# A two-layer hybrid backbone on 8 cores: modulation blocks inside the recurrence, weight buffers set out by use, an output projection with its inputs issued sooner, and a last tile on a shorter path

## The chip, the cores and the metric

One Trainium2 chip; the program runs on all 8 of its cores, each on its own share of the batch, with no exchange between them. The metric is the device time in microseconds of the slowest core. Engine names in the rows: PE (matmul), PEld (its weight loads), DVE (vector), ACT (scalar), POOL (GpSimd), SP (sync, which here only issues DMAs).

## The reference, cut to what matters

Each core takes two context sequences of 256 tokens and one latent sequence of 1024: 1536 tokens of width 1024, 12 tiles of 128.

```python
def even_layer(x, cond, h0f, h0b, p):
    shift, scale, gate = adaln(cond, p["ada_w"], p["ada_b"])   # silu(cond) @ w + b, 3 x 1024
    h = x * (1 + scale) + shift
    proj = h @ p["w_in"]
    ya, hf, hb = ssd_mixer(proj[..., :A_IN], h0f, h0b, p)      # conv of 4, two chunked scans, gated RMS norm
    yb = conformer_conv_mixer(proj[..., A_IN:], p)             # GLU, conv of 31, LayerNorm, swish, gate
    y = jnp.concatenate([ya, yb], axis=-1) @ p["w_out"]
    x = layer_norm(ALPHA * x + gate * y, p["ln_g"], p["ln_b"])
    return x, hf, hb

def odd_layer(x, cond, p):
    shift, scale, gate = adaln(cond, p["ada_w"], p["ada_b"])
    h = x * (1 + scale) + shift
    y = chunk_gmlp_mixer(h @ p["w_in"], p) @ p["w_out"]        # LayerNorm of v, 128 x 128 mixing, gate
    return layer_norm(ALPHA * x + gate * y, p["ln_g"], p["ln_b"])
```

## The kernel before, in words

Each engine has a program of its own, written out by hand. A name is raised by the writer (`up`) and waited for by the reader (`of`); what stands behind a waiting instruction on its engine waits too.

**Setup and conv phase.** Four blocks `ada(0, 0..3)` give shift and scale of layer 0. Tokens are transposed into `hT` in three blocks `tb` of 512. The conformer branch runs in rounds `ct` 0 to 9: `branch_tile(ct, tb)` (L394, three outputs of 8 matmuls) for channel tile ct, and two rounds later `convolve` (L418) and `sums` (L429, L431, the LayerNorm's statistics). The conv input u goes through DRAM (`uD`) to be laid out anew, and its result goes to `cD`. The conv's Toeplitz matrices `T2` are made on POOL by `taps(ct)` (L1415) from the table `wtab`. Behind rounds 2 to 8 stands one modulation block each: `ada(L, blk)` is a 1024 x 512 slice of the layer's adaLN matrix. Blocks 0 to 3 are shift and scale (L362, 32 matmuls of 2 columns), 4 and 5 the gates (L405, 8 of 512 columns).

**Weights.** Three slots of 1 MB (`wslot`) take every weight of layer 0 and the `ug` weights of layer 1. Load i goes to slot i % 3, in one list; each load waits for the last use of load i - 3. POOL issues them (L1408).

**Recurrence.** One loop over n from -13 to 51 is in every engine's program, with a = n // 12 + 1 and st = n % 12. In group a the steps prepare head group a: raw projections (`raw`, L496), the four-tap conv (`conv4`, L507 and L510), transposes (`tokens`, L521, copied by DVE in L1196), the z gate (`gate_z`, L529), while the chunks n = 0 to 47 scan group a - 1 (L539 to L588). Group a = 0 has no chunks: here the branch is finished. `spread_stats` (L488) spreads the statistics over the partitions, and for each ct SP loads `cD` back to one of three buffers `cv3`, DVE scales it (`branch_scale`, L1177), POOL adds (`branch_add`, L1422), ACT takes the silu (L805, L806) into the single buffer `sil`, DVE gates (`branch_gate`, L1185), and SP stores to `ltD`, the left-hand side of the output projection. `ada(1, 5)` stands in step 1. SP also brings the exponent rows of each block of four chunks, 16 small loads (`rows_in`, L1615 and L1616).

**Output projection and layer 1.** For each token tile c: SP loads `ltt` (`lhs_in`) and the residual `xt`; PE makes two outputs of 16 matmuls (`out_tile`, L660) on banks 0 to 2; DVE adds the residual (L1313, L1315) and takes statistics; ACT normalizes; POOL applies the norm's weights (L1569, L1571); PE transposes and projects v (`v_tile`, L680) with the weights `wv`, three of whose four loads POOL issues once `yo(3, 2)`, the last scan output, is there. Then the `ug` phase (L713) and a second output projection, whose tile 11 ends the program.

## Time and profile before

| | |
|---|---|
| median of 3 runs | 1338.31 us (1336.5 to 1339.9) |
| the profiled execution | 1339.02 us |
| its span on the slowest core (core 3) | 1337.4 us |
| spans of the 8 cores | 1319.1 to 1337.4 us |
| granted clock, mean | 0.888 on core 3 |
| PE, DVE, POOL, ACT busy | 76%, 51%, 36%, 36% |
| DMA of a core | 128.35 MB in 100733 packets, mean 96 GB/s |

The time of an execution is the span of its slowest core and a little around it. Busy shares are means over stages with different limits, so the stages have to be read apart.

### The profile page before, as it was taken

The page shows a single profiled execution, that of the slowest core. Times are in us where ns is not written, and L with a number is a line of the kernel's source. Part 1 is how long each engine was busy: PE and PEld are TensorE (multiplying, and loading weights), DVE is VectorE, ACT ScalarE, POOL GpSimd, SP SyncE. Part 2 cuts the span into 40 slices and gives each one's busy share as a digit, 9 for nine tenths or more (in the row PEclk, how much of TensorE's full clock was granted, in tenths as well). Part 3 has the DMA queues.
Part 4 walks back from the last instruction along what each step waited for, and adds up shares of the span by engine and source line. Part 5 has one row for each costly group of instructions (what it writes and reads, how often), then busy time and mean ns, then how long its engine had stood idle before and what let it go on. Part 6 is the DMA issues. An engine that isn't in the chain of part 4 may idle for free.

```text
span 1337.4 us, 18508 instructions; the slowest of 8 cores (1319.1 to 1337.4 us)
## 1 busy us (share of the span) xinstructions
PE 1016.9 (76%) x5747; PEld 493.7 (37%) x5747; DVE 679.2 (51%) x1025; ACT 476.6 (36%) x794; POOL 481.2 (36%) x412
## 2 busy tenths in 40 slices
PE   0577888967436787777777663698888899999994
PEld 0343444544112332333333221244344444444442
DVE  4343457432426544544554575265555655555675
ACT  2122333333245555456456543033334311111222
POOL 1018355353237346336423454142223000000475
PEclk9988999988578998898798755799999999999998
DMA  9958866797242210210202053942215953331242
GB/s 178 204 191 113 142 115 142 132 172 163 67 110 70 42 26 17 49 26 18 52 17 41 25 89 109 230 161 94 81 60 108 227 75 48 48 48 16 71 150 110
DMA packets 100733, 128.35 MB, mean 96 GB/s; under 512 B 42040, under 2 KB 83384, under 8 KB 96544
## 3 DMA queue, kind: packets, MB, share of 16 engines
q0 software_dynamic: 36032, 48.21, 24.5%
q1 hardware_dynamic: 64608, 78.98, 19.1%
q8 instruction: 50, 0.82, 0.3%
q14 instruction: 43, 0.35, 0.1%
HBM read 140.19 MB, written 35.18 MB: 131 GB/s over the span
## 4 chain that ended last, share of the span: by engine, by line
PE 53%; DVE 13%; DMA 10%; issue 10%; ACT 8%; POOL 4%; SPq 1%; DVEq 0%; POOLq 0%; ACTq 0%
PE ps L713 13%; PE ps L660 9%; PE ps L496 7%; PE ps L394 6%; PE ps L680 3%; PE ps L529 3%; DMA arena<-ada 3%; POOL arena L1415 2%; DMA arena<-cD 2%; DMA arena<-ltD 2%; DMA arena<-wxbc 2%; PE ps L556 2%; ACT ps L845 2%; PE ps L510 2%; PE ps L382 1%
## 5 line engine op out<-in xcount | busy, mean ns | idle before, releaser
L660 PE MATMUL ps<-arena 128*128 128x512 bf16 x768 | 176.1, 389 | 17.5 <-DMA arena<-ltD 17.5
L713 PE MATMUL ps<-arena 128*128 128x512 bf16 x768 | 175.2, 381 | 3.5 <-DVE arena L1373 3.5
L394 PE MATMUL ps<-arena 128*128 128x512 bf16 x576 | 134.6, 390 | 13.7 <-DVE arena L1106 8.6
L1569 POOL TENSOR_TENSOR arena<-arena 128x1024 f32<-128x1024 f32 x24 | 56.4, 2350 | 199.5 <-ACT arena L942 199.5
L496 PE MATMUL ps<-arena 128*128 128x512 bf16 x384 | 102.1, 425 | 33.3 <-DVE arena L1196 23.9
L1242 DVE SCALAR_TENSOR_TENSOR arena<-ps,arena 128x512 bf16<-128x512 f32 x96 | 61.9, 685 | 126.3 <-ACT ps L845 113.4
L660 PEld LDWEIGHTS ps<-arena 128*128 128x128 bf16 x768 | 76.6, 100 | 116.0 <-issue 29.0
L1415 POOL TENSOR_TENSOR arena<-arena 128x640 bf16<-128x640 f32 x64 | 84.5, 1372 | 81.3 <-PE ps L418 81.3
L713 PEld LDWEIGHTS ps<-arena 128*128 128x128 bf16 x768 | 72.9, 98 | 84.8 <-issue 5.8
L1495 POOL TENSOR_TENSOR arena<-arena 128x512 bf16<-128x512 bf16 x48 | 51.2, 1066 | 142.2 <-PE ps L588 136.1
L680 PE MATMUL ps<-arena 128*128 128x512 bf16 x384 | 89.1, 385 | 17.2 <-ACT arena L957 17.2
L1106 DVE SCALAR_TENSOR_TENSOR arena<-arena,ps 128x256 bf16<-128x256 f32 (+1 forms) x32 | 57.2, 1881 | 87.2 <-ACT arena L765 79.9
L394 PEld LDWEIGHTS ps<-arena 128*128 128x128 bf16 x576 | 56.4, 100 | 86.3 <-issue 26.3
L978 ACT ACTIVATE arena<-ps 128x512 f32<-128x512 f32 x48 | 28.8, 600 | 144.4 <-PE ps L713 144.4
L529 PE MATMUL ps<-arena 128*128 128x512 bf16 x192 | 60.2, 482 | 16.7 <-DVE arena L1196 16.7
L496 PEld LDWEIGHTS ps<-arena 128*128 128x128 bf16 x384 | 40.1, 107 | 86.8 <-issue 54.4
L1381 DVE TENSOR_TENSOR arena<-ps,arena 128x512 f32<-128x512 f32 x48 | 33.3, 693 | 71.1 <-PE ps L713 65.7
L1486 POOL TENSOR_TENSOR arena<-arena 128x256 bf16<-128x256 bf16 x88 | 57.4, 675 | 32.7 <-PE ps L539 32.6
L933 ACT ACTIVATE arena<-arena 128x1 f32<-128x1 f32 x24 | 7.1, 294 | 168.9 <-DVE arena L1323 168.9
L1313 DVE TENSOR_TENSOR arena<-ps,arena 128x512 f32<-128x512 f32 x48 | 33.2, 692 | 66.3 <-PE ps L660 39.4
L1408 POOL DMA_DIRECT2D arena<-wug x16 | 14.1, 882 | 143.3 <-PE ps L704 121.3
L845 ACT ACTIVATE ps<-ps 128x512 f32<-128x512 f32 x96 | 51.8, 579 | 32.5 <-PE ps L556 32.2
(192 smaller groups left out, 1751.7 us busy)
## 6 DMA issues: line engine op xcount, KB each, us to landing
arena<-ada POOLq DMA_DIRECT2D x12, 1024.0 KB, 13.3
arena<-xin SPq DMA_DIRECT2D x16, 512.0 KB, 9.7
arena<-wout POOLq DMA_DIRECT2D x8, 1024.0 KB, 11.9
arena<-wug POOLq DMA_DIRECT2D x16, 512.0 KB, 6.8
cD<-arena SPq DMA_DIRECT2D x8, 784.0 KB, 6.1
arena<-cD SPq DMA_DIRECT2D x8, 784.0 KB, 5.1
arena<-wbr POOLq DMA_DIRECT2D x8, 768.0 KB, 15.4
arena<-ltD SPq DMA_DIRECT2D x12, 512.0 KB, 4.9
```

Of the source, the lines that this page charges most:

```text
L394: m = e.matmul(b, w[:, k, j * 128:(j + 1) * 128], hT[:, k, tb * 512:(tb + 1) * 512], start=(k == 0), stop=(k == 7))
L496: m = e.matmul(b, S1[:, k, jt * 128:(jt + 1) * 128], hT[:, k, tb * 512:(tb + 1) * 512], start=(k == 0), stop=(k == 7))
L529: m = e.matmul(b, S2[:, k, j * 128:(j + 1) * 128], hT[:, k, tb * 512:(tb + 1) * 512], start=(k == 0), stop=(k == 7))
L660: m = e.matmul(b, V[:, c, kt, :] if L_ else ltt[c % 3][:, kt, :], w[:, k, :], start=(kt == 0), stop=(kt == 15))
L680: m = e.matmul(b, hT[:, k, c * 128:(c + 1) * 128], wv[vb][:, k, :], start=(k == 0), stop=(k == 7))
L713: m = e.matmul(b, w[:, k, (1 - j) * 128:(2 - j) * 128], hT[:, k, tb * 512:(tb + 1) * 512], start=(k == 0), stop=(k == 7))
L845: e.activation(b, b, AF.Exp).then_inc(*up("act_scan", "L", g, d, i))
L1106: a = e.scalar_tensor_tensor(u[:, :, o:o + w // 8].rearrange("p q j -> p j q"), bA2[i % 2][:, so:so + w].rearrange("p (j q) -> p j q", q=8 ...
L1242: e.scalar_tensor_tensor(MT[d][i % 2], ps[bank_of[("ex", g, d, i)]].rearrange("p (r i) -> p r i", r=4), 1.0, CBm[d][:, q * 128:(q + 1) * 1 ...
L1415: e.tensor_tensor(T2[ct % 2][:, g, :].rearrange("p (w c) -> p w c", c=16), wtab[:, ct * 8 + g, :].unsqueeze(2).broadcast_to([128, 40, 16]) ...
L1486: t = e.tensor_tensor(v464(xdd[k % 2][:, i, :]), v464(sets[g % 2]["x_tok"][:, c, :]), bc_p(wdd[:, c, hsl]), ALU.mult)
L1569: e.tensor_tensor(xt[c % 3], xh[c % 3], lnp["lng"], ALU.mult).then_inc(*up("pool_ln", "lnout_g", L_, c))
```

## The change

Four things are done.

1. **Modulation blocks.** The seven blocks `ada` of rounds 2 to 8 and the one of step 1 now stand in the recurrence, at the steps of the table `ADA`: both gates of both layers in group 0, shift and scale of layer 1 in group 1. The bias of the gates is loaded in halves, when it is needed.
2. **Buffers by use.** Each load names its slot: S1 in slot 0, S2 in slot 1, `ada` in slot 2; the three blocks of `out0` take slots 0, 1 and 2 in turn. The branch gets four buffers `cv4` for three `cv3`. Taps 0 and 1 are made right after the first branch loads, once `wtab` and the first two token blocks allow it; `wtab` is loaded sooner, the loads of krow and wdt come behind two more branch loads.
3. **Output projection.** SP issues the first three left-hand tiles at n = 46, and the last statistics of the scan (`block_squares(3, 2)`) stand behind the first output tile, in bank 3. The loads of `wv` also wait for the second residual tile. The left-hand exponent rows of two chunks come in one DMA: 12 loads a block in place of 16.
4. **The last tile** of layer 1 is normalized on DVE alone (ACT gives only the rstd), and stored in two halves.

```diff
-        cv3 = [A.f32(8 * NC).rearrange("p (g j) -> p g j", g=8)] + cv2
+        cv4 = [A.f32(8 * NC).rearrange("p (g j) -> p g j", g=8)]
...
+        cv4 += [A.f32(8 * NC).rearrange("p (g j) -> p g j", g=8)] + cv2
...
         for blk in range(4):
-            loads.append((("ada", 0, blk), [(kn(ada_d[0][blk], 8), 0)]))
-        ADA = [(0, 4), (0, 5)] + [(1, blk) for blk in range(6)]
...
+            loads.append((("ada", 0, blk), [(kn(ada_d[0][blk], 8), 0)], blk % 3))
+        for ct in range(8):
+            loads.append((("branch", ct), [(kn(wbr_d[ct], 8), 0)], (ct + 1) % 3))
+
+        ADA = {(0, 1): (0, 4), (0, 4): (0, 5), (0, 6): (1, 4), (0, 8): (1, 5), (1, 1): (1, 0), (1, 4): (1, 1), (1, 7): (1, 2), (1, 10): (1, 3)}
+        for L_, blk in ADA.values():
+            loads.append((("ada", L_, blk), [(kn(ada_d[L_][blk], 8), 0)], 2))
         for g in range(4):
-            loads.append((("S1", g), [(kn(wxbc_d[g], 8), 0)]))
-            loads.append((("S2", g), [(kn(wz_d[g], 8), 0)]))
+            loads.append((("S1", g), [(kn(wxbc_d[g], 8), 0)], 0))
+            loads.append((("S2", g), [(kn(wz_d[g], 8), 0)], 1))
...
@@ tensor @@
-                if 2 <= ct < 9:
-                    ada(*ADA[ct - 2])
...
             def block_squares(g, blk):
                 e.wait_ge(*of("sq", g, blk))
-                b = ring((0, 1), "ssq", g, blk)
+                b = bank(3, "ssq", g, blk) if (g, blk) == (3, 2) else ring((0, 1), "ssq", g, blk)
...
-            for n in range(-13, 52):
+            for n in range(-13, 49):
...
                 if 0 <= a < 4 and st in (8, 9, 10):
                     gate_z(a, (0, 2, 1)[st - 8])
+                if (a, st) in ADA:
+                    ada(*ADA[(a, st)])
...
                     out_tile(0, c, (0, 1, 2))
+                if c == 0:
+                    block_squares(3, 2)
...
@@ vector: the last tile @@
+            e.scalar_tensor_tensor(y, x, v[:, 0:1], lnp["lng"], ALU.subtract, ALU.mult).then_inc(*up("dve_out", "centred"))
+            e.wait_ge(*of("centred"))
+            e.wait_ge(*of("lrstd", 1, 11))
+            for nh in range(2):
+                sl = slice(nh * 512, (nh + 1) * 512)
+                e.scalar_tensor_tensor(x[:, sl], y[:, sl], v[:, 2:3], lnp["lnb"][:, sl], ALU.mult, ALU.add).then_inc(*up("dve_out", "lnhalf", nh))
...
@@ gpsimd @@
+            load("branch", 2)
+            e.wait_ge(*of("wtab"))
+            e.wait_ge(*of("xT", 0, 7))
+            taps(0)
+            e.wait_ge(*of("xT", 1, 7))
+            e.wait_ge(*of("xs", 4))
+            taps(1)
+            load("branch", 3)
+            load("branch", 4)
...
+            for ct in range(2, 8):
+                e.wait_ge(*of("conv", (ct - 2) * 4 + 3))
+                load(*("branch", ct + 3) if ct < 5 else (("S1", 0), ("S2", 0), ("ada", 0, 4))[ct - 5])
+                taps(ct)
...
+                if 0 <= a < 4 and st == 7:
+                    load(*("S1", a + 1) if a < 3 else ("out0", 0, 0))
+                elif 0 <= a < 4 and st == 11:
+                    load(*("S2", a + 1) if a < 3 else ("out0", 0, 1))
+                if (a, st - 1) in ADA and (a, st - 1) != (1, 10):
+                    load("ada", *later[(a, st - 1)])
...
             e.wait_ge(*of("yo", 3, 2, 1))
+            e.wait_ge(*of("xt", 0, 1))
             for vb in range(1, 4):
...
@@ sync @@
+                if n == 46:
+                    for c in range(3):
+                        lhs_in(c)
...
                     ct = st - 4
-                    if ct + 3 < 8:
+                    if ct + 4 < 8:
                         e.wait_ge(*of("bsilu", ct))
```

In the warm-up of the recurrence, PE's rows from the first raw tiles on (L496, now L494, raw tiles; L488, now L486, the spreading; L405 a block of gates; L507, L510, now L505, L508, the four-tap conv; L521, now L519, the transposes). Before:

```order
L496 MATMUL ps<-arena 128x512 x24
L488 MATMUL ps<-arena 128x196 x16
L405 MATMUL ps<-arena 2x512 x8
L496 MATMUL ps<-arena 128x512 x24
L507 MATMUL ps<-arena 128x256 x8
L510 MATMUL ps<-arena 128x512 x8
L507 MATMUL ps<-arena 128x256 x8
L510 MATMUL ps<-arena 128x512 x8
L521 MATMUL ps<-arena 128x128 x12
L496 MATMUL ps<-arena 128x512 x16
L521 MATMUL ps<-arena 128x128 x12
```

The same place with the change:

```order
L494 MATMUL ps<-arena 128x512 x24
L486 MATMUL ps<-arena 128x196 x16
L494 MATMUL ps<-arena 128x512 x16
L405 MATMUL ps<-arena 2x512 x8
L494 MATMUL ps<-arena 128x512 x8
L505 MATMUL ps<-arena 128x256 x8
L508 MATMUL ps<-arena 128x512 x8
L505 MATMUL ps<-arena 128x256 x8
L508 MATMUL ps<-arena 128x512 x8
L519 MATMUL ps<-arena 128x128 x12
L494 MATMUL ps<-arena 128x512 x16
L405 MATMUL ps<-arena 2x512 x8
```

The gate block of step 1 is another one and stands behind the raw tiles of its step, and a second one stands in step 4.

POOL's rows at the same time (`TENSOR_TENSOR` of 1568 columns is `branch_add`, wxbc an S1 block, wz an S2 block). Before:

```order
L1422 TENSOR_TENSOR arena<-arena 128x1568
L1408 DMA arena<-wxbc 128x4096
L1422 TENSOR_TENSOR arena<-arena 128x1568 x6
L1408 DMA arena<-wz 128x8x256
L1422 TENSOR_TENSOR arena<-arena 128x1568
```

With the change:

```order
L1435 TENSOR_TENSOR arena<-arena 128x1568 x2
L1423 DMA arena<-ada 128x4096
L1435 TENSOR_TENSOR arena<-arena 128x1568 x3
L1423 DMA arena<-ada 128x4096
L1435 TENSOR_TENSOR arena<-arena 128x1568 x2
L1423 DMA arena<-wxbc 128x4096
L1423 DMA arena<-ada 128x4096
L1435 TENSOR_TENSOR arena<-arena 128x1568
```

Three loads of modulation blocks now stand between the additions, the last of them behind the S1 block.

SP's rows at the beginning of the output projection (gD the gates, rows the norm's weights, `ltD<-arena` the stores of the scan's last blocks, `arena<-ltD` the left-hand tiles, xin the residual). Before:

```order
L1695 DMA arena<-gD 128x2048
L1697 DMA arena<-rows 128x1024 x2
L1683 DMA ltD<-arena 128x4x128 x6
L1708 DMA arena<-ltD 128x2048
L1716 DMA arena<-xin 128x1024
L1708 DMA arena<-ltD 128x2048
L1716 DMA arena<-xin 128x1024
```

With the change:

```order
L1733 DMA arena<-gD 128x2048
L1735 DMA arena<-rows 128x1024 x2
L1721 DMA ltD<-arena 128x4x128 x2
L1692 DMA arena<-ltD 128x2048 x3
L1721 DMA ltD<-arena 128x4x128 x4
L1744 DMA arena<-xin 128x1024 x3
```

The three left-hand tiles are issued ahead of four of the six stores.

## Rows read from the trace of the kernel before

**Rows 1.** Windows of core 3: engines' busy us, granted clock, DMA share, GB/s

```profile
305.00:422.00 117.00, 63.29 (x282) 29.84 (x283) 42.80 (x55) 44.62 (x49) 46.70 (x26) 0.75 0.42 101
760.00:856.00 96.00, 48.81 (x288) 21.43 (x287) 54.91 (x77) 35.17 (x63) 41.01 (x40) 0.57 0.53 114
...
534.00:647.00 113.00, 84.21 (x508) 38.47 (x507) 54.21 (x82) 62.23 (x98) 49.34 (x55) 0.86 0.15 30
```

**Rows 2.** Timeline of PE in the conv phase: start, us, what, [idle before]

```profile
138.17 1.90 PE L405 MATMUL ps<-arena 128*2 128x512 bf16 x8
...
144.41 6.96 PE L394 MATMUL ps<-arena 128*128 128x512 bf16 x24 [1.83 <-DMA arena<-wbr]
...
195.90 0.94 PE L362 MATMUL ps<-arena 128*128 128x2 bf16 x32
```

**Rows 3.** One line of DVE: count, ns min/median/max, first and last start

```profile
L1315 DVE SCALAR_TENSOR_TENSOR arena<-arena x48: 693/694/2644, 848.3 to 1323.1; 128x512 f32<-128x512 f32 x48
```

**Rows 4.** Timelines of PE and ACT, then the chain's load, around 300 us

```profile
305.27 5.01 PE L496 MATMUL ps<-arena 128*128 128x512 bf16 x16 [9.38 <-DMA arena<-wxbc]
...
311.85 5.79 PE L488 MATMUL ps<-arena 128*128 128x196 f32 x32
...
300.45 0.37 ACT L883 ACTIVATE arena<-arena 128x196 f32<-128x196 f32 x1 [0.37 <-ACT arena L881]
...
282.94 22.09 DMA arena<-wxbc
```

**Rows 5.** The chain that ended last, a turn of the warm-up

```profile
381.03 2.20 ACT arena L806
383.29 4.99 DMA arena<-cD
388.85 1.50 DVE arena L1177 x3
390.35 1.68 DVE arena L1185
```

**Rows 6.** Timeline of PE, the z projection of group 0

```profile
405.48 6.10 PE L529 MATMUL ps<-arena 128*128 128x512 bf16 x16 [14.95 <-DVE arena L1196]
```

**Rows 7.** Group of one line, 305 to 422 us; then POOL's weight loads

```profile
L1422 POOL TENSOR_TENSOR arena<-arena 128x1568 f32<-128x1568 f32 x8 | 32.1, 4020 | 76.2 <-DVE arena L1177 56.1 <-ACT arena L795 20.1
...
arena<-ada POOLq DMA_DIRECT2D x12, 1024.0 KB, 13.3
...
arena<-wxbc POOLq DMA_DIRECT2D x1, 1024.0 KB, 9.3
```

**Rows 8.** The chain at 799 us (row loads), then PE's timeline

```profile
795.25 0.47 SPq L1616
...
799.98 7.04 DMA arena<-rowD
...
807.36 0.58 PE L556 MATMUL ps<-arena 63*128 63x512 bf16 x1 [5.54 <-DMA arena<-rowD]
```

**Rows 9.** Timelines of PE and DVE from the scan's end to tile 1

```profile
827.94 1.01 PE L596 MATMUL ps<-arena 128*128 128x512 bf16 x2 [7.71 <-ACT arena L868]
838.55 9.80 PE L660 MATMUL ps<-arena 128*128 128x512 bf16 x32 [9.59 <-DMA arena<-ltD]
856.00 9.61 PE L660 MATMUL ps<-arena 128*128 128x512 bf16 x32 [7.66 <-DMA arena<-ltD]
...
847.46 0.69 DVE L1313 TENSOR_TENSOR arena<-ps,arena 128x512 f32<-128x512 f32 x1 [15.35 <-DMA arena<-xin]
```

**Rows 10.** DMA issues: KB each, median us to landing; wv in 800 to 870 us

```profile
arena<-x1D SPq DMA_DIRECT2D x12, 512.0 KB, 3.7
...
arena<-wv POOLq DMA_DIRECT2D x3, 1024.0 KB, 20.3
```

**Rows 11.** Timelines of DVE and POOL at the very end

```profile
1326.66 0.21 DVE L1323 BATCH_NORM_AGGREGATE arena<-arena 128x2 f32<-128x12 f32 x1 [0.17 <-DVE arena L1318]
...
1331.84 2.34 POOL L1571 TENSOR_TENSOR arena<-arena 128x1024 f32<-128x1024 f32 x1
```

202 lines of the change are left out of this document (96 added, 106 removed).

## The prediction

> **What bounds the kernel now.** I read the stretches first, by the table of windows, and then in each the chain that ended last and the queues that it names. The profiled execution took 1339.0 us: a span of 1337.4 us and 1.6 us around it. That is 0.7 us over the median of the runs shown (1338.3), so a sum made on this execution holds for the median to 0.1%. From 0.3% (4 us) on, a measurement of this kernel can be told from no change.
>
> A group of the recurrence at work has PE busy for 84 of 113 us at a granted clock of 0.86. The weak places are the warm-up of the recurrence, where PE works 63 of 117 us at 0.75, and the hand-over to the output projection, 49 of 96 at 0.57 [rows 1]. The reader is to see there that PE is not the limit in those two, and that every microsecond of waiting in them is also one at a lower clock. The change aims at just these two, at the seven modulation blocks that lie in the conv phase, and at the tail. I take the places in order of time.
>
> **Conv phase (100 to 296 us).** Seven `ada` blocks leave it. A block of gates is 8 matmuls in 1.9 us, a block of shifts and scales 32 in 0.94 [rows 2]. Those in rounds 2 and 3 give back 1.8 us each, those in rounds 4, 5 and 6 0.8 each; what lies in rounds 7 and 8 gives nothing, since the end of the phase waits for the last trip of u through DRAM, which starts from DVE and not from PE. Round 3 waited 1.8 us for its weights [rows 2]: with seven 1 MB loads out of POOL's queue that wait goes. Where DVE's table work makes PE wait, in rounds 4 and 6, DVE starts its chain sooner, since it needn't wait for the ada bank and read it first: it gains up to one more block's time each, and I put 1.5 and 0.9 us. Sum: 1.8+1.8+1.8+0.8+0.8+0.8+1.5+0.9 = 10.2 us back.
>
> Against it stands the new place of the first two sets of taps. `taps(1)` now runs on POOL from about 81 to 91 us, over DVE's eight position sums for the third block of tokens. What a POOL instruction does to a DVE instruction with two operands in SBUF is in the tail: L1315, of the same width, takes 0.69 us alone and up to 2.64 beside POOL's norm weights [rows 3]. Eight sums at 1.5 more each (some 2.2 in place of 0.7) are 12 us at most, none at least; the taps cover the sums only for their first half, and I take 3.5. The krow loads, which now stand behind two weight loads and so end near 124 us instead of 108, would make the first statistics matmul wait by about the same amount, so the two are one term and not two. Below, then: -6.7 us for the phase, bounds -10 and +2.
>
> The Trainium skill has a rule on this ("SBUF — State Buffer", Who interferes with whom): a DVE instruction with two SBUF inputs and a POOL instruction that reads SBUF shut each other out for a whole instruction. By that rule each position sum could wait for one tap; the term would be near +10 instead of +3.5 and the sum 6.5 us later. L1315 agrees that it is no small tax; how often the two meet here no row of before shows.
>
> **Begin of the recurrence.** PE sat 9.4 us until the first S1 block arrived, whose load had been issued at 282.9 and took 22.1 us [rows 4]. Slot 0 is now free from round 5 on, so this load lies far ahead. What is late next is ACT: it ends the statistics 5.0 us after the last sums (at 295.9, which is 305.27 less the wait, to 300.8 [rows 4]), then reads the first bank (0.6), PE does the third raw tile (8 matmuls of 512 columns, 1.9 [rows 2]) and the spreading matmuls (5.8 [rows 4]). That is 13.3 us from the last sums to the end of the spreading, against 21.7 now (295.9 to 317.6): -8.4. `cvin 0` keeps step, since SP has 24 row loads before it instead of 32; an issue of the kind that is halved takes 0.47 [rows 8] and a gap, so it saves 8 x 0.5 = 4 us there.
>
> **Warm-up (317.6 to 411.4 us).** The chain shows a ring: ACT's second silu 2.2 (and 1.3 for the first), a load of cv 5.0, DVE's scale 2.0, DVE's gate 1.7, silu again: 12.3 us from 381.0 to 393.3, which is 392.0 and the first silu [rows 5]. The gate of tile ct stands on DVE behind the scale of tile ct+3, which waits for the buffer that the silu of ct gives back. PE waits for DVE's copies behind that: 14.95 us before the z projection [rows 6]. With four buffers the scale ahead of that gate is the one whose load the silu before has released, so two silus share one trip; 12.3 us go for two tiles. Then PE's own work limits. Of the 63.3 us that it is busy from 305 to 422 [rows 1], 12.3 lie before 317.6 and some 7 after 411.4; three more gate blocks of 1.9 come in: 49.7 us at the clock granted here. On top come new waits. The transposes of step 5 wait for a scale and a copy, 3 us. Slot 2 alone serves all later ada blocks, and each load is issued a step after the block before was used, behind a branch_add of 4.0 us on POOL [rows 7]. An ada load lands after 13.3 us [rows 7]; PE has four raw tiles (4 x 1.9) to cover block (1,4): 5.7 us of waiting. Block (1,5) is issued behind the next S1 load, 2 x 9.3 us [rows 7], and is covered by two convolutions, a transpose and z (6.1 [rows 6], 14 in all): 4.6 us. So 63 us in place of 93.8: -31. Bounds: -45 with no wait, 0 if the branch tiles stay the limit.
>
> **Recurrence.** Four blocks of 0.94 us go to steps 1, 4, 7 and 10 of the second group, to an engine that is busy for 84 of 113 us in a group [rows 1]: taken in full, +4; bounds 0 (a gap takes them) and +8 (a ring bank waits for DVE each time). Their loads have three steps of some 9 us each as cover for 13.3. The row loads of a block fall from 16 to 12 issues. Only for the last but one block is that on the path: PE waited 5.5 us for rows whose last load was issued by 800.0 and landed 7.0 us later [rows 8]. 4 x 0.5: -2.
>
> **Output projection.** PE is done with the scan at 820.2 and starts the first tile at 838.55, stands 7.7 us, and starts the second at 856.0 [rows 9]. Moved: the three left-hand tiles are issued at step 46, on SP right behind the store of block (3,0) at about 804, past the stores of (3,1) and (3,2) and their waits for DVE. They land before 820. The weights of the first half are there. So tile 0 runs from 820.2 to 830.0 (9.8 at this clock), then the last squares (until now 827.9 [rows 9]), then one half of tile 1 until banks 0 to 2 are full, near 835. `yo` follows the squares by 4.2 us, so SP issues the residual load near 835.5; with POOL's three wv loads now held until the second residual has landed it should land in some 4 us (a 512 KB load of x1D takes 3.7 [rows 10]) instead of 14. DVE reads the first bank at 840.2, and tile 1 is done by 843.7 against 865.6: -21.9. The price: the wv loads start at 841 instead of 833; they took 20.3 us [rows 10], and v_tile(0) would want the last at 860, which costs some 1.5. Taken: -20.5; bounds -22 and -10 (weights late by a whole load of 10 us).
>
> **Tail.** After the last variance at 1326.87 now: two small ACT steps, nmr, 1.2 us of Identity, two POOL passes of 2.34 to 1334.2, then the store [rows 11]. After: one DVE pass of 1024 columns beside ACT's two steps (2 x 0.69 [rows 3]), two halves of 0.69, each stored on its own. 1326.9+1.5+0.7+0.7 = 1329.8 in place of 1334.2: -4.4; bounds -3 and -6.
>
> **Sum.** -6.7 -8.4 -31 +4 -2 -20.5 -4.4 = -69.0. 1339.0 - 69.0 = 1270.0; on the median 1338.3 it is 1269. I predict 1270 us, and 1250 to 1290 as this case's own range.
>
> **Rivals.**
> (a) The warm-up does not shorten. For it: ACT's two silus (1.3+2.2 us) and POOL's 4.0 us per tile are both serial, DVE's gate has two operands in SBUF and meets POOL as L1315 does, and the three load waits could grow. Against it: none of these sums to 12 us per tile. Time: 1270 + 31 = 1301. Chance 0.20.
> (b) The output projection starts sooner but gives the gain back: the residual load is as slow as now (its issue at 833.2, DVE's first read at 847.5 [rows 9]), or PE waits for wv at the first v_tile. For it: wv starts 8 us later. Against: each lot has the queues more to itself. Time: 1270 + 12 = 1282; inside my range. Chance 0.15.
> (c) Slower than before: the one-slot chain. All eight blocks after the conv phase share slot 2, and seven of these loads are issued only after the use of the block before. If PE met each of them uncovered, at the 22.1 us of the slow load in [rows 4], it would be 155 us, less the 11 already counted: 1270 + 144 = 1414. It decides from an average of 11.5 us of uncovered wait a block on (80/7). Against it: the four in the second group have 28 us of cover each. Chance 0.03.
> (d) The steps cancel: conv phase and warm-up give only the earlier S1 load, the rest goes into port meetings and late loads, near 1320 to 1340. Chance 0.07.
> The forecast itself keeps 0.55.
>
> **How the numbers follow.** Low end: -10, -8.5, -45, 0, -2.5, -22, -6 is 1245; all of them together are unlikely, and I put the low end at 1248. High end: (a) with 5 us more is 1306. That leaves out (c), (d) and a little of both flanks, some 0.17. Faster by over 0.3%: 0.55 + 0.20 + 0.15 and most of (d) and the flanks, 0.94; within 0.3%: 0.02; slower: 0.04.
>
> **What would show it.** In the profile after: the last sums at 289 (284 to 297); no wait of PE for wxbc; the end of the spreading 13 us after the last sums; silus of the branch at 6 to 7 us from one to the next instead of 12 to 18; PE waiting for `arena<-ada` near steps 6 and 8 of the warm-up, once or twice, 4 to 8 us; the second group 3 to 5 us longer than the third; the first L658 within 1 us of the last scan matmul, and tile 1 done 23 us after it; nothing of POOL behind the last variance. The prediction is wrong in its main part if silu to silu stays over 10 us, or if waits for ada pass 25 us together.

## The result, and the profile after

The changed kernel takes 1334.5 us, the kernel before 1339.2 (medians of 20 runs each). The ratio is 0.9953, 95% interval 0.9938 to 0.9968: some 6 us faster, where 69 were forecast. The forecast of 1270 us and its range up to 1306 were wrong. Four of the 20 runs of the changed kernel took 1400 to 1420 us, with the cores of one or both dies at a lower clock; the ratio leaves them out.

To see where the rest went, I cut the span at marks that both kernels have, on all eight cores. The marks are: DVE's first reduction behind the last sums; the first matmul for a state; DVE's output of a block (`yo`) at step 36 of the recurrence; the last matmul of the first value tile; the end. Each number is the middle (median) of the eight cores, and so are the stretches and the times of the last sums given below, where no core is named. (The middle core's whole span hardly moved; the slowest one's fell by 2.8 us, from 1337.4 to 1334.6.)

```
stretch                              before    after   moved   forecast
start to the last sums                291.8    322.4   +30.6    -6.7
last sums to the first state          116.9     84.6   -32.3   -39.4
first state to the output, step 36    346.8    362.2   +15.4    +4
step 36 to the first value tile       130.7    122.7    -8.0   -22.5
value tile to the end                 441.6    436.7    -4.9    -4.4
```

(The forecast's -2 for row loads lies in the fourth stretch, with the -20.5 of the output projection.) So the tail came as forecast, the warm-up gave most of what was forecast, the recurrence and the output projection missed by 11 and 14 us, and one term, the conv phase, had the wrong sign and was off by 37 us. First the windows of the slowest core, which answer to [rows 1] (busy us of PE, PEld, DVE, ACT, POOL, then the granted clock, DMA share, GB/s):

```profile
core 7: us, PE busy (x) PEld busy (x) DVE busy (x) ACT busy (x) POOL busy (x), PEclk, DMA share, GB/s
305.00:422.00 117.00, 71.21 (x348) 34.29 (x348) 51.33 (x62) 49.69 (x58) 54.06 (x37) 0.87 0.69 156
534.00:647.00 113.00, 85.98 (x533) 39.70 (x531) 54.52 (x86) 61.27 (x97) 48.25 (x53) 0.83 0.16 30
760.00:856.00 96.00, 62.47 (x355) 27.29 (x354) 59.59 (x84) 41.32 (x72) 43.34 (x43) 0.62 0.45 108
```

PE does more in the two weak stretches (71 us and not 63, 62 and not 49), at a higher clock in the first. They are no longer the places that lost most. That place is the conv phase. Here is who PE waited for between 100 us and the last sums, in the kernel before and then in the changed one (total us, times, longest):

```profile
PE ps L429 <- ACT arena L738: 9.3, 10, 3.1
PE ps L418 <- DMA arena<-uD: 8.7, 2, 7.9
PE ps L394 <- DVE arena L1106: 8.6, 4, 3.7
```

```profile
PE ps L418 <- DMA arena<-uD: 23.0, 2, 14.3
PE ps L394 <- DVE arena L1106: 21.6, 4, 7.1
```

Waits for u rose by 14 us, and those for DVE's gated tile by 13. L1106 isn't slow itself; what stands ahead of it on DVE is. One turn of the phase, timelines of POOL and of DVE in the changed kernel (start, us, what, [idle before]):

```profile
181.96 0.94 POOL L1423 DMA_DIRECT2D arena<-wbr  x1 [22.32 <-PE ps L418]
182.93 3.86 POOL L1428 TENSOR_TENSOR arena<-arena 128x640 bf16<-128x640 f32 x3
...
181.93 0.55 DVE L1063 TENSOR_TENSOR arena<-arena 128x384 f32<-128x384 f32 x1
182.59 10.79 DVE L1054 CAST arena<-arena 128x384 bf16<-128x384 f32 x1
193.48 0.56 DVE L1057 TENSOR_TENSOR arena<-arena 128x384 f32<-128x384 f32 x1
194.15 0.36 DVE L1054 CAST arena<-arena 128x384 bf16<-128x384 f32 x1
195.28 0.36 DVE L1054 CAST arena<-arena 128x384 bf16<-128x384 f32 x1
195.55 2.35 DVE L1106 SCALAR_TENSOR_TENSOR arena<-arena,ps 128x256 bf16<-128x256 f32 x2
```

(The row of three taps is cut by the window; the run is of eight and 10.2 us.) The cast takes 0.36 us when alone and 10.79 here, as long as POOL's run of eight taps. All four turns with table work show it on this core (11.5, 10.8, 9.0 and 10.7 us with what the row holds besides), and on the other seven the longest wait of each turn is 8.8 to 11.0 us as well. In the kernel before, the same work met the same taps and took turns with them, one tap of 1.3 us each (no DVE instruction on two SBUF operands or cast there takes over 1.5 us, in four turns on eight cores):

```profile
166.59 11.61 POOL L1415 TENSOR_TENSOR arena<-arena 128x640 bf16<-128x640 f32 x8 [17.26 <-PE ps L418]
...
171.17 1.30 DVE L1054 CAST arena<-arena 128x384 bf16<-128x384 f32 x1
172.57 1.48 DVE L1057 TENSOR_TENSOR arena<-arena 128x384 f32<-128x384 f32 x1
174.16 1.29 DVE L1054 CAST arena<-arena 128x384 bf16<-128x384 f32 x1
```

What the diff moved there is one line: a weight load used to be issued behind the taps, and is now issued between POOL's wait and the taps.

Two more places of the changed kernel. In the warm-up and the first steps, timelines of PE, DVE, ACT and POOL:

```profile
360.03 1.90 PE L405 MATMUL ps<-arena 128*2 128x512 bf16 x8 [1.33 <-DMA arena<-ada]
379.37 3.57 PE L405 MATMUL ps<-arena 128*2 128x512 bf16 x8 [6.88 <-DMA arena<-ada]
407.47 3.32 PE L405 MATMUL ps<-arena 128*2 128x512 bf16 x8 [4.31 <-DMA arena<-ada]
...
411.03 0.68 DVE L1038 TENSOR_TENSOR arena<-ps,arena 2x512 f32<-2x512 f32 x1 [12.63 <-PE ps L405]
...
417.76 1.30 ACT L803 ACTIVATE arena<-arena 128x512 f32<-128x512 f32 x1 [13.90 <-DVE arena L1183]
...
411.33 0.59 POOL L1423 DMA_DIRECT2D arena<-ada  x1 [11.69 <-PE ps L405]
411.95 4.04 POOL L1476 TENSOR_TENSOR arena<-arena 128x512 bf16<-128x512 bf16 x4
415.95 5.48 POOL L1502 TENSOR_TENSOR arena<-arena 128x256 bf16<-128x256 bf16 x6
```

PE waits for three modulation weights, 12.5 us in all (1.3, 6.9 and 4.3). Behind the last of them stand DVE (which reads the block before it may go on to the gate of the branch) and POOL (which wants the slot for the next load, with the diagonals and the state weights queued behind). And then the same lock-out as in the conv phase comes once more: POOL's issue stands right ahead of the four diagonals, and DVE's gate of a branch tile waits until their run ends:

```profile
412.24 5.43 DVE L1183 TENSOR_TENSOR arena<-arena 128x1536 bf16<-128x1536 f32 x1
```

It takes 5.4 us on all eight cores, and 1.75 where it meets nothing; it lies on the chain that ended last. And at the output projection, timelines of PE, SP and DVE:

```profile
835.33 8.36 PE L658 MATMUL ps<-arena 128*128 128x512 bf16 x32 [0.51 <-ACT arena L850]
843.53 0.60 PE L594 MATMUL ps<-arena 128*128 128x512 bf16 x2
854.29 12.59 PE L658 MATMUL ps<-arena 128*128 128x512 bf16 x48 [6.68 <-DVE arena L1312]
894.48 3.57 PE L678 MATMUL ps<-arena 128*128 128x512 bf16 x8 [12.79 <-ACT arena L957]
...
865.49 0.33 SPq L1754 DMA_DIRECT2D x1D<-arena  x1
879.02 0.33 SPq L1744 DMA_DIRECT2D arena<-xin  x1
...
885.21 0.69 DVE L1312 TENSOR_TENSOR arena<-ps,arena 128x512 f32<-128x512 f32 x1 [12.26 <-DMA arena<-xin]
```

The first part is as forecast: the first tile starts 0.5 us after the last scan matmul (it was 18.3), tile 1 is done some 23 us after it. Then the last bank of the first value tile waits 12.8 us (9.8 to 13.4 on the eight cores; 1.9 to 2.0 in the kernel before).

### The profile page after: what moved, and what is told of

Read it like the earlier page. It is cut to its first block, busy times and chain, and to the rows that moved or that the text cites. A ratio compares the mean times of both kernels' runs of the same rounds, so it can differ in the third digit from the quotient of the medians.

```text
span 1334.6 us, 18468 instructions; the slowest of 8 cores (1318.2 to 1334.6 us)
## 1 busy us (share of the span) xinstructions
PE 1026.8 (77%) x5747; PEld 497.0 (37%) x5747; DVE 708.4 (53%) x1027; ACT 476.7 (36%) x793; POOL 474.5 (36%) x410
## 4 chain that ended last, share of the span: by engine, by line
PE 57%; DVE 13%; DMA 11%; issue 9%; ACT 7%; POOL 2%; SPq 1%; DVEq 0%; ACTq 0%; POOLq 0%
PE ps L713 13%; PE ps L658 11%; PE ps L394 7%; DMA arena<-ada 6%; PE ps L494 6%; PE ps L527 4%; PE ps L678 3%; PE ps L554 2%; PE ps L418 1%; ACT ps L843 1%; PE ps L508 1%; PE ps L382 1%; DMA arena<-krow 1%; DMA x1D<-arena 1%; PE ps L505 1%
## 5 line engine op out<-in xcount | busy, mean ns | idle before, releaser
L394 PE MATMUL ps<-arena 128*128 128x512 bf16 x576 | 140.2, 402 | 27.5 <-DVE arena L1106 21.6
L494 PE MATMUL ps<-arena 128*128 128x512 bf16 x384 | 98.7, 414 | 10.9 <-DVE arena L1194 8.8
L1106 DVE SCALAR_TENSOR_TENSOR arena<-arena,ps 128x256 bf16<-128x256 f32 (+1 forms) x32 | 57.2, 1880 | 92.4 <-ACT arena L765 83.7
L537 PE MATMUL ps<-arena 128*128 128x256 bf16 x88 | 20.9, 328 | 55.8 <-DVE arena L1221 33.9
## 6 DMA issues: line engine op xcount, KB each, us to landing
arena<-ada POOLq DMA_DIRECT2D x12, 1024.0 KB, 12.5
arena<-wout POOLq DMA_DIRECT2D x8, 1024.0 KB, 10.5
arena<-wbr POOLq DMA_DIRECT2D x8, 768.0 KB, 13.3
```

The source lines that it names most:

```text
L394: m = e.matmul(b, w[:, k, j * 128:(j + 1) * 128], hT[:, k, tb * 512:(tb + 1) * 512], start=(k == 0), stop=(k == 7))
L494: m = e.matmul(b, S1[:, k, jt * 128:(jt + 1) * 128], hT[:, k, tb * 512:(tb + 1) * 512], start=(k == 0), stop=(k == 7))
L1106: a = e.scalar_tensor_tensor(u[:, :, o:o + w // 8].rearrange("p q j -> p j q"), bA2[i % 2][:, so:so + w].rearrange("p (j q) -> p j q", q=8 ...
```

## The experiments

Ratios are to the kernel before on the same chip, with 95% intervals. The chips differ a little, so stretches of the traces are compared beside them.

**1. POOL's load behind the taps** (changed kernel)

```diff
                 e.wait_ge(*of("conv", (ct - 2) * 4 + 3))
-                load(...)
                 taps(ct)
+                load(...)
```

> The changed kernel with one edit in the conv phase: in each turn POOL builds its eight taps first and issues the weight load behind them, instead of load, then taps. Theory (order on POOL): a DMA issue right ahead of a run of eight taps is what shuts DVE's table work out for the whole run. Then the CASTs and the table product, 11.5, 10.8, 9.0 and 10.7 us in the changed kernel, cost one or two taps each again (1.3 to 2.7 us), PE's waits for the gated tiles of DVE fall from 21.6 us to about 9, the last sums come about 12 us sooner (near 310 instead of 321.6), and the time is 0.986 to 0.989 of the kernel before. Rival (moment of arrival): DVE's table work is ready at the very moment at which the run of taps starts, and loses the port for the whole run whatever stands ahead of it; then the waits of 9 to 11 us stay, last sums near 321, and the time is 0.995 of the kernel before.

Measured: 0.9823 (0.9765 to 0.9882). The last sums come at 297.6 us and not 322.4. The same turn, DVE beside a run of taps that starts at 177.41 and takes 11.53 us:

```profile
177.84 1.30 DVE L1063 TENSOR_TENSOR arena<-arena 128x384 f32<-128x384 f32 x1
179.23 1.29 DVE L1054 CAST arena<-arena 128x384 bf16<-128x384 f32 x1
180.63 1.49 DVE L1057 TENSOR_TENSOR arena<-arena 128x384 f32<-128x384 f32 x1
```

DVE starts 0.4 us into the run, at about the same moment as in the changed kernel, and takes turns again. So the moment of arrival is out. It is so in all four turns on all eight cores: no wait over 1.5 us. PE's waits for the gated tiles fall from 21.6 to 11.0 us. The gain of 25 us is twice the forecast of this run. With it goes a higher clock: TensorE's granted clock from 140 to 280 us is 0.98 on most cores, against 0.89 to 0.93. How much of the gain is the clock's, no run separates.

**2. The same order put into the kernel before**

```diff
                 load(3 + 2 * ct)
+                if ct < 8:
+                    e.wait_ge(*of("conv", (ct - 2) * 4 + 3))
                 if ct < 9:
                     load(4 + 2 * ct)
```

> The kernel before with one wait moved: from turn 2 of the conv phase on, the load of the next branch weights is issued behind POOL's wait for the shift matmuls and right ahead of the taps, instead of behind the taps of the turn before. Theory (order on POOL): DVE's table work, 0.74 to 2.7 us an instruction before, meets waits of about 10 us in each of the four turns, PE waits for the gated tiles 5 to 8 us more in each, and the kernel is 10 to 25 us slower (1.008 to 1.019). Rival (moment of arrival): DVE's table work still starts 2 to 4 us into the run of taps, as in the kernel before, and goes on taking turns with the taps, one tap each; the time is within 0.3% of the kernel before, or a few us longer where weights land late.

Measured: 1.0398 (1.0371 to 1.0426), far above both. Timelines of POOL and DVE, then PE's gated-tile matmuls from 100 to 345 us as a group (busy us, mean ns, idle before and whom for):

```profile
173.04 0.89 POOL L1408 DMA_DIRECT2D arena<-wbr  x1 [24.40 <-PE ps L418]
173.94 10.22 POOL L1415 TENSOR_TENSOR arena<-arena 128x640 bf16<-128x640 f32 x8
...
176.50 8.08 DVE L1063 TENSOR_TENSOR arena<-arena 128x384 f32<-128x384 f32 x1
184.69 0.36 DVE L1054 CAST arena<-arena 128x384 bf16<-128x384 f32 x1
...
L394 PE MATMUL ps<-arena 128*128 128x512 bf16 x465 | 114.7, 406 | 45.2 <-DMA arena<-wbr 36.4 <-DVE arena L1077 8.6 <-DVE arena L1106 0.2
```

DVE arrives 2.6 us into the run and still waits until the run ends. So the lock-out appears with the order alone, at whatever moment DVE arrived in the turns of this run (on one core 8.5 us into the run of taps, and then for the 1.8 us that were left of it). The price of this run doesn't measure it, though: 36.4 us are branch weights that now land late, a side effect of my edit.

**3. A wait between the load and the taps** (changed kernel)

```diff
                 load(...)
+                e.wait_ge(*of("wtab"))
                 taps(ct)
```

> The changed kernel with a wait on a semaphore that has long been reached put between the weight load and the eight taps of each turn in the conv phase; nothing else moves. It asks what about the order matters. Theory (the DMA issue): a DMA issue of POOL right ahead of its run of taps shuts DVE's table work out for the run, wait or not; the four waits of 9 to 11 us stay and the time is 0.993 to 0.997 of the kernel before. Rival (the missing wait): where the taps were fair to DVE, a wait on a semaphore stood right ahead of them; if this is what does it, DVE's waits fall to one tap each and the time to about 0.983, as in the run with the taps first.

Measured: 0.9938 (0.9900 to 0.9975); the waits are 11.52, 10.80, 9.00 and 10.72 us, as without it:

```profile
183.13 0.95 POOL L1423 DMA_DIRECT2D arena<-wbr  x1 [21.20 <-PE ps L418]
184.10 10.23 POOL L1428 TENSOR_TENSOR arena<-arena 128x640 bf16<-128x640 f32 x8
...
183.75 10.80 DVE L1054 CAST arena<-arena 128x384 bf16<-128x384 f32 x1
```

So a missing wait instruction isn't it. What the locked turns share is the DMA issue right ahead of the run. What in it does it, no run shows, and one rival is left: this wait had long been reached, so POOL didn't stand in it, while in every turn in which DVE and POOL took turns POOL had sat idle for 5.6 us or more right ahead of its first tap.

An issue isn't needed either. On two of the eight cores of the changed kernel (1, here, and 6) one of DVE's position sums waited 4.2 and 3.3 us, until a run of 16 taps ended that had no issue in it or right ahead of it:

```profile
84.61 4.22 DVE L1019 TENSOR_TENSOR arena<-arena 128x512 f32<-128x512 f32 x1
...
67.87 20.42 POOL L1428 TENSOR_TENSOR arena<-arena 128x640 bf16<-128x640 f32 x16 [7.77 <-DMA arena<-wtab]
```

On core 7 the sums take turns with the same taps. So the edits show what the order costs and how to be rid of it, and not the mechanism.

**4. POOL's start as before** (changed kernel): row constants and dt weights, taps 0 and 1, then branch loads 3 and 4.

```diff
-            taps(0) ... taps(1)
-            load("branch", 3)
-            load("branch", 4)
             ...   (clears of rawpad, krow loads)
             e.dma_start(out=wdt, ...)
+            taps(0)
+            taps(1)
+            load("branch", 3)
+            load("branch", 4)
```

> The changed kernel with the start of POOL's work set back to the order of the kernel before: row constants and dt weights first, then taps 0 and 1, then the loads of branch weights 3 and 4. Theory (traffic): the first transfers of u (13.9 us to DRAM and 9 us back in the changed kernel) ran together with two branch loads and the 17 small loads of row constants; with these apart, PE's first wait for u is 8 us again and not 14.3, the position sums under tap 1 cost 0.68 us each again (3.3 us in all), and the last sums come 10 to 13 us sooner: 0.986 to 0.988 of the kernel before. Rival: the u transfer is slow by itself at this place (its layout), PE's wait stays 12 to 14 us, and only the 3.3 us of the position sums come back: 0.993.

Measured: 0.9814 (0.9777 to 0.9851); last sums at 307.8. The position sums are 0.68 us each again (the changed kernel had three at 1.80), and PE's first wait for u is 9.2 us and not 14.3. That is 8.4 of the 14.6 us. The trips of u through DRAM show where more of it may lie. The first store was not slow for the traffic: 11.6 us here and in the changed kernel, 12.2 in the kernel before. What the traffic slowed is its load back, 9.8 us in the changed kernel against 4.3 in the kernel before and 5.3 here, and the second store, 15.9 us against 6.2 and 7.0. The third store starts at 149.2 us in the changed kernel, at 136.6 here. How much of that reaches the last sums, no run shows.

**5. The first gate weights later** (changed kernel)

```diff
-                load(*(... (("S1", 0), ("S2", 0), ("ada", 0, 4))[ct - 5])
+                if ct < 7:
+                    load(*(... (("S1", 0), ("S2", 0))[ct - 5])
                 taps(ct)
...
             e.wait_ge(*of("sums", 31))
+            load("ada", 0, 4)
```

> The changed kernel with the load of the first gate weights (modulation block 4 of layer 0) issued behind the last sums instead of in turn 7 of the conv phase. Theory (traffic): at 296 us this 1 MB load ran beside the last transfers of u (9.5 and 7.7 us) and of cD; without it these land in 5 to 6 us, PE's wait of 8.75 us for the last u falls to 1 to 3 us and DVE's of 11.35 us for cD to about 4, and the last sums come 6 to 9 us sooner; the gate weights land by 335 us, well ahead of their use at 360 us: 0.989 to 0.991 of the kernel before. Rival: the transfers are slow because the whole chain of u and cD is late by then and closes up, not for the load; then PE's wait stays over 6 us and the time is 0.995.

Measured: 0.9892 (0.9866 to 0.9918); last sums at 317.3, 5.1 us sooner. The last store of u lands in 5.4 us instead of 9.1. A cause of its own, a little smaller than expected.

**6. Edits 1, 4 and 5 together**

```diff
                 e.wait_ge(*of("conv", (ct - 2) * 4 + 3))
+                taps(ct)
+                if ct < 7:
+                    load(*("branch", ct + 3) if ct < 5 else (("S1", 0), ("S2", 0))[ct - 5])
```

> The changed kernel with the three edits of the conv phase together: taps ahead of the load in each turn, the start of POOL's work as in the kernel before, and the first gate weights loaded behind the last sums. Theory (three separate causes, which add up): the last sums came 19.6, 10.3 and 4.2 us sooner with each alone, so they come near 288 us instead of 322, and the ratios (0.9953 less 0.0130, 0.0139 and 0.0061) add up to 0.962. Rival (a floor in the phase, so that the gains overlap): TensorE and ScalarE need their time for the gated tiles whatever DVE and the queues do; last sums stay at 295 us or later and the ratio is 0.970 or more.

Measured: 0.9690 (0.9669 to 0.9711); last sums at 285.5 us. The single gains, 24.8, 14.6 and 5.1 us, overlap by 8 (they make 44.5, together it is 36.9), so the ratio is nearer the rival's, while the last sums are as the theory had them. The phase now ends 6.3 us sooner than in the kernel before. The number to hold against it is not the forecast's -6.7 but its 10.2 us back, since the front of this version has no meetings with the position sums: once the three causes are gone, the moved blocks are worth some 4 us less than forecast.

**7. Modulation blocks ahead of the fill work** (changed kernel, the four of layer 1 in steps 1, 4, 7, 10)

```diff
 # PE, ahead of raw(), conv4(), gate_z(); the same on DVE ahead of tokens()
+                if (a, st) in ADA and a:
+                    ada(*ADA[(a, st)])
...
-                if (a, st) in ADA:
+                if (a, st) in ADA and not a:
```

> The changed kernel with the four modulation blocks of layer 1 that stand in the first group of the recurrence done ahead of the fill work of their step on TensorE, and read ahead of the token copies on DVE, instead of at the end of the step on both. Theory (order): between 420 and 507 us DVE waits 18.5 us in three waits for these matmuls, with the next chunk's work queued behind them, and this is what made the stretch from the first tile of group 1 to the output of its first chunk block 13.5 us longer than before; with the read earlier, 5 to 9 us of it come back: 0.988 to 0.992 of the kernel before. Rival (work, not order): the stretch is longer for the matmuls themselves (0.94 us each on 32) and for a clock of 0.76 to 0.83 at its start; then the time stays within 2 us, 0.994 to 0.997.

Measured: 0.9917 (0.9884 to 0.9950). Waits of DVE for these matmuls in the first steps, 418 to 507 us, in the changed kernel and in this one:

```profile
DVE arena L1032 <- PE ps L362: 18.5, 3, 8.0
```

```profile
DVE arena L1034 <- PE ps L362: 0.9, 1, 0.9
```

First state to step 12: 132.6 us instead of 137.0. The wait nearly goes, and 4.4 us of its 18.5 were on the path: a little under the range expected.

**8. Without these four blocks** (changed kernel; layer 1's shift and scale are left out of the computation)

```diff
-                if (a, st) in ADA:                      # PE; their loads on POOL go too
+                if (a, st) in ADA and not a:
...
+                    e.memset(modT[1][:, blk * 4:blk * 4 + 4, :], 0.0)   # DVE
```

> The changed kernel without the four modulation blocks of layer 1 in the first group of the recurrence: neither their weight loads nor their matmuls are there, and DVE fills their results with zeros (so the layer 1 modulation is left out of the computation). It prices the blocks at their new place. Theory: the blocks cost what the stretch grew by, 10 to 13 us: 0.986 to 0.988 of the kernel before. Rival: they cost the 4 us forecast for them, and the rest of the growth is from elsewhere (the weight loads of group 1 that now share the queues with the last rows of the branch): 0.992.

Measured: 0.9834 (0.9811 to 0.9856). First state to step 12 takes 124.7 us instead of 137.0; up to step 36, 349.1 instead of 362.2. So the blocks cost 13 us, not 4, and 2 of the 15.4 us by which the stretch grew are there without them. Of the 13 us 3.9 lie between the first state and the first tile of the next group (19.8 to 15.9 us), where POOL's wait of 11.7 us stood.

**9. The four blocks a group later** (changed kernel)

```diff
- ... (1, 1): (1, 0), (1, 4): (1, 1), (1, 7): (1, 2), (1, 10): (1, 3)}
+ ... (2, 1): (1, 0), (2, 4): (1, 1), (2, 7): (1, 2), (2, 10): (1, 3)}
...
+                elif (a, st) == (1, 6):
+                    load("ada", 1, 0)
```

> The changed kernel with the four modulation blocks of layer 1 in the second group of blocks of the recurrence later (steps 1, 4, 7, 10 of the group after), and the first of their weight loads at step 6 of the group before, where POOL waits for nothing. Theory (the place): in the group right behind the branch the blocks cost 12.3 us (the middle of the cores, from the first state to the output at step 12: 137.0 us with them, 124.7 without), of it about 4 us because POOL stands in the wait of that load with the work for the states queued behind it; a group later the blocks cost 4 to 6 us, and the time falls by 6 to 9 us: 0.988 to 0.991. Rival (the blocks cost the same wherever they stand): DVE waits for the matmuls at the end of a step there as well; the later group grows by 10 us or more and the time stays at 0.994 to 0.997.

Measured: 0.9899 (0.9844 to 0.9954). The first steps are as without the blocks (123.8 us to step 12), but the next group takes 121.7 instead of 112.8. In all 358.9 us to step 36: 3.3 us are back, about what POOL's wait had cost, and 9.8 of the 13.1 went along. The ratio lies in the theory's range and its interval reaches the rival's; the stretches speak for the rival but for POOL's wait.

**10. Without the wait for the residual rows** (changed kernel)

```diff
             e.wait_ge(*of("yo", 3, 2, 1))
-            e.wait_ge(*of("xt", 0, 1))
             for vb in range(1, 4):
```

> The changed kernel without POOL's wait for the residual rows of tile 1 ahead of its three loads of value weights, as in the kernel before. Theory: TensorE's wait of 12.8 us ahead of the last bank of the first value tile is for the value weights, which this wait holds back; without it the wait falls to about 2 us and the end comes 8 to 11 us sooner: 0.987 to 0.989 of the kernel before. Rival: the three loads of 1 MB then run beside the first residual rows, tile 1 of the output projection is done later by as much as the value tile gains, and the time stays at 0.994 to 0.997.

Measured: 0.9938 (0.9915 to 0.9960). On core 7 the wait ahead of the last bank falls to 3.1 us, and a new one comes up ahead of tile 3:

```profile
867.11 9.41 PE L658 MATMUL ps<-arena 128*128 128x512 bf16 x32 [9.07 <-DMA arena<-ltD]
```

From the first output matmul to the first value tile it takes as long as before, 61.9 us against 61.7 (middle of cores 4 to 7). The bytes changed places.

**11. The value loads split** (changed kernel)

```diff
-            e.wait_ge(*of("xt", 0, 1))
             for vb in range(1, 4):
+                if vb == 2:
+                    e.wait_ge(*of("xt", 0, 1))
...
+                if c == 4:     # in the norm loop: the wsT load, which stood ahead of it
```

> The changed kernel with the first of the three late loads of value weights issued ahead of POOL's wait for the residual rows, into the stretch from 835 to 845 us where the queues are busy 0.11 of the time, and the load of the spatial weights (0.5 MB) four tiles later. Theory (queues full from 865 to 885 us): 1.5 MB less stands in the queues when the first normalized tile is stored and residual row block 3 is loaded; the store lands in 5 to 8 us instead of 13.5, TensorE's wait ahead of the last bank of the first value tile falls from 12.8 to 4 to 8 us, the stretch from the first output matmul to that bank from 61.8 to 56 to 59 us: 0.991 to 0.993. Rival: the bytes only change places, as in the run that dropped the wait, and some other load (the left factor of tile 3) is late instead; 0.994 to 0.996.

Measured: 0.9861 (0.9793 to 0.9929). The stretch is 59.9 us, 1.9 shorter; the wait ahead of the last bank is 5.7 to 9.6 us on the eight cores (it was 9.8 to 13.4); the store of the first tile lands in 10.0 us on core 7 instead of 13.5. It lies between the two theories: a smaller pile helps, the stretch stays bound by the queues.

**12. The branch results ahead of the decay rows** (changed kernel)

```diff
                 if ct == 8:
+                    (gate_bias and the loads of cv4[0], cv4[1], which stood behind)
                     e.wait_ge(*of("rowD"))
                     rows_in(0)
                     rows_in(1)
```

> The changed kernel with SP's loads of the first two branch results issued ahead of the 24 loads of decay rows instead of behind them. Theory: the first scale of the branch waits 3 to 7 us for these loads after the statistics are spread (from the last sums to it 15.7 us as the middle of the cores, and not 13.3); issued at about 316 us they land by 325 and that stretch falls to 13 to 14 us, the time by 2 to 3 us: 0.993. Rival: the wait only moves to the next two results, or the decay rows land late at the start of the recurrence; 0.995 to 0.997.

Measured: 0.9929 (0.9885 to 0.9972). From the last sums to the first scale it is 8.1 us instead of 15.7, but to the first state 82.1 instead of 84.6: most of it is waited for later.

**13. Without the gate blocks of layer 1 in the warm-up** (changed kernel; layer 1's gate is left out of the computation)

```diff
-                if (a, st) in ADA:                       # PE; loads on POOL and biases on SP go too
+                if (a, st) in ADA and ADA[(a, st)] not in ((1, 4), (1, 5)):
...
+                    e.memset(gsm[0:2, nh * 512:(nh + 1) * 512], 0.5)    # DVE
```

> The changed kernel without the two gate blocks of layer 1 in the warm-up of the recurrence: no weight loads, no matmuls, and DVE writes a constant in place of these gates (so the layer 1 gate is left out of the computation). Theory (the loads through one slot bound the warm-up): from the last sums to the first state the changed kernel takes 84.6 us (the middle of the cores) where 76.3 were forecast; with only two of the four blocks left it takes 76 to 78, and since POOL's load of the next block then has a free slot, the stretch from the first state to the first tile of group 1 falls from 19.8 to 15.9 us: 0.985 to 0.988 of the kernel before. Rival (the branch's own chain of loads, scales and silus bounds it): the warm-up stays within 3 us, only the 3.9 us of POOL's wait come back: 0.990 to 0.993.

Measured: 0.9796 (0.9711 to 0.9880). Last sums to first state is 75.9 us, first state to the next group's first tile 15.4: both as the theory had them. The silus of the branch come every 8.0 us on average (347.2 to 403.0 on core 1, seven from one to the next), in the changed kernel every 10.6.

**14. Versions from the findings**

Each is the changed kernel with edits shown above: d_five with 1, 4, 5, 9 and 12; d_mod with 1, 4, 5, 9 and 7 (in the later group); d_mod_wv is d_mod with 11, and d_all is d_mod_wv with 12.

> A version from the findings: the three edits of the conv phase, the branch results loaded ahead of the decay rows, and the modulation blocks of layer 1 a group later. Theory (the causes lie apart in time and add up): 0.969 for the three, less 0.002 and 0.006: 0.961. Rival: what is gained ahead of the output projection is lost there, since its rows and weights are bound by the queues; 0.966 or more.

Measured: 0.9688 (0.9615 to 0.9760), the rival's number, for another reason than the rival's. Last sums to first state is 86.2 us, no gain from edit 12, and four of the cores had a lower clock in the conv phase (below).

> The three edits of the conv phase, the four modulation blocks of layer 1 a group later with POOL's load where it waits for nothing, and in that group the matmuls ahead of the fill work on TensorE and their reads ahead of the token copies on DVE. Theory (three parts of the blocks' price: 3.9 us of POOL's wait, 4.3 us of order, 4 us of work): the stretch from the first state to the output at step 36 falls from 362 to 354 to 355 us, and the time from 0.969 to 0.962 to 0.964. Rival (the order costs elsewhere in the later group, where TensorE is the bound): 358 us or more and 0.966 to 0.969.

Measured: 0.9624 (0.9559 to 0.9689); first state to step 36 takes 351.6 us. With POOL's wait and the order mended, the four blocks cost 2.5 us over the run without them, within the forecast's 4 us of plain work. On six cores the clock was lower in the conv phase (below): the last sums come at 298.2 us.

> The version with the conv phase mended and the layer 1 modulation blocks a group later and ahead of the fill work, and on top of it the split loads of the value weights. Theory: the gains of places that lie apart in time add up: 0.9624 for the first part, less about 0.002 for the stretch from the first output matmul to the first value tile (59.9 instead of 61.8 us): 0.958 to 0.963. Rival (the clock): on cores that hold back the granted clock in the conv phase to 0.80, a version that waits less is held back more, and the slowest core stays where it was; 0.963 to 0.970.

Measured: 0.9586 (0.9533 to 0.9639), 1289.9 us against 1346.7 on its chip. The lowest ratio of all, some 3.7% ahead of the changed kernel, though its interval overlaps those of d_mod and d_all; last sums at 286.4, first output matmul to the value tile 59.4 us.

> All findings in one version: the conv phase mended, the layer 1 modulation blocks a group later, the split loads of value weights, and SP's loads of the first two branch results ahead of the decay rows. Theory: the stretch from the last sums to the first state falls by another 2.5 us, as it did in the changed kernel: 0.956 to 0.961. Rival (the weights of the gate blocks bound the warm-up, so that an earlier first scale gives nothing back): as without it, 0.958 to 0.963.

Measured: 0.9641 (0.9606 to 0.9677). Last sums to first state is 85.6 us, against 87.2 without edit 12. The intervals of the two overlap; edit 12 is not shown to help.

**15. The last tile alone** (kernel before): the three edits of the diff on the last tile, DVE's two passes, POOL's loop up to tile 10, SP's two stores.

```diff
-            for c in range(NT + 1):
+            for c in range(NT):
...
+            e.scalar_tensor_tensor(y, x, v[:, 0:1], lnp["lng"], ALU.subtract, ALU.mult)
+            for nh in range(2): e.scalar_tensor_tensor(x[:, sl], y[:, sl], v[:, 2:3], lnp["lnb"][:, sl], ...)
```

> The kernel before with the last tile of the change alone: DVE normalizes tile 11 of the second output projection by itself in two halves, each stored when it is done. Theory: the stretch from the last variance to the end falls from 10.5 to 5.9 us in the kernel before as it did in the changed one, and the time is 0.9965 to 0.9970. Rival (the end is set by another core's or tile's store as well): only half of it shows in the time; 0.998 to 1.000.

Measured: 0.9969 (0.9934 to 1.0003). The stretch from the value tile to the end is 436.6 us instead of 441.6. The size is the one expected; the interval of the time alone doesn't tell it from no change.

## Why the prediction was wrong, by its own steps

**Conv phase: -6.7 forecast, +30.6 measured. This is the step that failed.** Its sum took back PE's time for the `ada` blocks and added one term for port meetings, 3.5 us for the position sums. That one was sized well (three sums at 1.80, 3.3 us on core 7; on cores 1 and 6 one sum at 4.22 and 3.30). The krow loads landed near 140 us and not 124, but that cost PE only 0.5 us. But the edit also turned "taps, then load" into "load, then taps", and I read this as only freeing the queue of seven loads. I even gave DVE's table work in rounds 4 and 6 a gain of 2.4 us, and it was this work that was shut out for four runs of taps: mending the order gives 24.8 us by itself, where the three edits together give 36.9. The rest are transfers that I had counted as free because POOL issues them in idle time. Two branch loads and the row constants beside the first two trips of u are part of 14.6 us, the gate load beside the last one is 5.1. The forecast put the taps over the position sums and the late krow loads into one term, and left out what else would be in the queues.

The Trainium skill says ("SBUF — State Buffer", Who interferes with whom) that DVE and GpSimd lock each other out of a shared port pair for a whole instruction, and that issue order decides who blocks. The position sums on core 7 and the kernel before agree, with waits of one tap. In the changed kernel DVE waited for a run of eight instructions, 10.2 us, and on cores 1 and 6 a position sum for three; there the measurement decides.

**Begin of the recurrence: -8.4, right.** The spreading ends 13.0 us after the last sums on core 7, and PE doesn't wait for the S1 block. The first scale comes later than that, 15.7 us after the sums, for its cv load behind 24 row loads; earlier loads gave 2.5 us.

**Warm-up: -31 forecast, some 8 us of it didn't come. The four buffers work; the waits were too small.** Two silus do share one trip (7 to 9 us from the one to the other on core 7, then 11 to 20 to the next pair). But over the whole warm-up they come every 10.6 us, and "over 10 us" was the prediction's own sign for its main part being wrong. The waits for `ada` came to 12.5 us in three blocks against 10.3 forecast in two (the other 3 us of the 13.3 were for transposes), and I counted each only on PE. Behind the last one DVE stood 12.6 us with the branch gate queued behind its read, and ACT 13.9 for that gate; 3.7 of them are the lock-out of the gate behind POOL's issue, which the forecast had nowhere. From the last sums to the first state the sum should have been 76.3 and was 84.6; without the last two blocks it is 75.9.

**Recurrence: +4 forecast for the blocks, +15.4 measured in their stretch. The term was mis-sized.** The four blocks cost 13.1 us: about 4 of work, 4.4 since DVE reads each in order behind PE's fill work (the upper bound of +8 had named such a wait, on a PSUM bank), 3.9 since POOL stood in a wait for the slot with the diagonals and the state weights behind it. I had counted that wait as free. All of the growth lies ahead of step 12 of the scan (121.8 us before, 137.0 after, from the first state on), where the blocks stand; the next two stretches of twelve steps take 112.8 and 112.4 us, as before (112.6 and 112.7). The -2 of the row loads gave 0.4: step 36 to 48 takes 61.4 us instead of 61.8.

**Output projection: -20.5 forecast, -7.6 measured** (from step 48 on, 68.9 to 61.3 us)**.** Up to tile 1 each step came as forecast. Then rival (b) happened in part, by a third way: not the first residual load and not the value weights themselves, but the store of tile 0, which took 13.5 us in queues that are full from 865 to 885 us. SP stood in its wait, so residual block 3 was loaded late, so ACT could not empty the value banks. I had priced the late value loads only by when they land (1.5 us), not by what they delay. The two ways tried to move these loads gave 0 and 1.9 us.

**Tail: -4.4, right** (-4.9, and -5.0 by itself).

**The rivals.** (d), steps that cancel at 1320 to 1340, is what came, and its text names both causes, port meetings and late loads (though the warm-up did give its part). I gave it 0.07, though the sum rested on five moved loads of which only the ends were priced. (a) and (c) didn't come.

## What to carry to other kernels

Where an engine both issues DMAs and computes beside a neighbour that shares its ports, look at what stands right ahead of each run of its instructions, and try the loads behind the run. A moved load or wait has three prices: when it lands, what it slows in the queues meanwhile, and what is queued behind the waiting instruction on its own engine; ask for all three, on POOL and DVE as on PE. And cut both traces at common marks on all cores before looking for causes: here it took one table to see that the parts aimed at had worked and a part thought safe had lost 31 us.
